# A two-headed streaming mixer layer: order of the second stage's last two bodies

## What was changed

It does three things. VectorE's `o_done` no longer goes where its `out` token stands: it is held until the next `done` token, which stands behind `keep_w`, or until the next `o_scaled`. The loads of the combined weights move from SyncE's queue to ScalarE's, with the same waits. And the place of `x12`, empty in bodies 15 and 16, is filled: in body 15 with three of the six pieces of block 16's `x10` (which leave the end of body 14), in body 16 with three pieces of output product. Since a round can now end after one that was begun later, the signals count rounds by the order in which they end (`FULL_NO`), the banks as before by the order in which they begin.

```diff
 DVE_BODY = """
-    zc:0 masked:1 -mixed:x10 -low:1 even:0 keep_w:1 mixed:x12 -bonus:0 out -r ...
+    zc:0 masked:1 -mixed:x10 -low:1 even:0 keep_w:1 done mixed:x12 -bonus:0 out -r ...
-    out masked:2 zc:1 decay out even:1 keep_w:2 normed:0 ... out masked:3 zc:2
+    out masked:2 zc:1 decay out even:1 keep_w:2 done normed:0 ... out masked:3 zc:2
-    clamp:0 even:2 mixed:x0 keep_w:3 clamp:1 low:0 out ...
+    clamp:0 even:2 mixed:x0 keep_w:3 done clamp:1 low:0 out ...
-    -td masked:4 zc:3 beta a mixed:x8 strict:0 out strict:1 even:3 keep_w:4 normed:1 ...
+    -td masked:4 zc:3 beta a mixed:x8 strict:0 out strict:1 even:3 keep_w:4 done normed:1 ...
 """.split()
...
+        elif name == "done":
+            yield "done", None
...
         elif e + 2 > LAST and name in XROUNDS:
-            if name != "x12":
+            if name != "x12" or e == LAST:
                 for _ in range(n):
                     yield "room", None
+            elif e + 1 == LAST:
+                yield from script_jobs("x10", arg, LAST, n)
+        elif e + 2 == LAST and token == "x10" and n == 4:
+            yield from script_jobs(name, arg, LAST, 1)
...
+            if job == "done":
+                jobs += held
+                held = []
+                continue
...
             while arg >= -1 and todo and todo[0][0] <= marks[arg]:
-                late.append(todo.pop(0)[2:])
+                unit = todo.pop(0)[2:]
+                if unit[0] == "o_done":
+                    held.append(unit)
+                    continue
+                if unit[0] == "o_scaled":
+                    late += held
+                    held = []
+                late.append(unit)
...
+def full_order():
+    ends = {}
+    for n, (job, arg) in enumerate(j for jobs in PE_JOBS for j in jobs):
+        if job == "piece":
+            ends[arg[:2]] = n
...
+    return sorted(ROUND_KEYS, key=ends.get)
+
+FULL_NO = {key: n for n, key in enumerate(full_order())}
...
-            def get_tw(i):
-                if i == 0:
-                    sp.wait_ge(d_full.sem, d_full.at(ROUND_NO[LAST, "x10"], 1))
-                    sp.wait_ge(ow_ok.sem, 2 * KT)
...
-                sp.dma_start(t_hi[i], c["tw_d"][i, 0]).then_inc(*ow_in[i].up(0))
-                sp.dma_start(t_lo[i], c["tw_d"][i, 1]).then_inc(*ow_in[i].up(0))
...
+            def get_tw(i):
+                if i == 0:
+                    act.wait_ge(d_full.sem, d_full.at(FULL_NO[LAST, "x10"], 1))
+                    act.wait_ge(ow_ok.sem, 2 * KT)
...
+                act.dma_start(t_hi[i], c["tw_d"][i, 0]).then_inc(*ow_in[i].up(0))
+                act.dma_start(t_lo[i], c["tw_d"][i, 1]).then_inc(*ow_in[i].up(0))
```

More of the change, by code:

```diff
@@ L1331 @@
 DVE_BODY = """
[L1332 to L1335, removed]
+    zc:0 masked:1 -mixed:x10 -low:1 even:0 keep_w:1 done mixed:x12 -bonus:0 out -r -bonus:1 next:0 join_o:1 lor_low mixed:x4
+    out masked:2 zc:1 decay out even:1 keep_w:2 done normed:0 next:1 mixed:x6 join_o:2 gated:0 out masked:3 zc:2
+    clamp:0 even:2 mixed:x0 keep_w:3 done clamp:1 low:0 out unit:0 unit:1 next:2 join_o:3 k_prime mixed:x2 out
+    -td masked:4 zc:3 beta a mixed:x8 strict:0 out strict:1 even:3 keep_w:4 done normed:1 rkk next:3 join_o:4 gated:1
     kappa out
@@ L1420, in opening_jobs @@
                 name, _, arg = token.partition(":")
-                if name not in STEP + AHEAD + POST + ("out", "td"):
+                if name not in STEP + AHEAD + POST + ("out", "done", "td"):
                     yield from script_jobs(name, arg, b, int(n or 1))
@@ L1528, in side_program @@
         done.append(jobs)
-    done.append([j[2:] for j in todo])
+    done.append(held + [j[2:] for j in todo])
     return done
@@ L1552 @@
 ROUND_KEYS = list(ROUND_NO)
+def full_order():
[3 more added lines that the diff above has]
+            ends[arg[:2]] = n
+        elif job == "out":
+            ends["out", arg[0], arg[1] // 6] = n
+        elif job in ("xs", "kn", "bs"):
+            ends.update({(arg, job + str(k)): n for k in range(2)})
+        elif job == "rank":
+            ends.update({(arg[0], r % arg[1]): n for r in ("lw%d", "la%d")})
+        elif job == "centre":
+            ends.update({(job, arg, k): n for k in range(2)})
+        elif job == "variance":
+            ends[job, arg] = n
+    return sorted(ROUND_KEYS, key=ends.get)
+FULL_NO = {key: n for n, key in enumerate(full_order())}
 AT = {}
@@ L1558 @@
 EARLY = ("x12", "x4", "x6")
-assert [ROUND_NO[0, r] for r in EARLY] == [0, 1, 2]
+assert [ROUND_NO[0, r] for r in EARLY] == [FULL_NO[0, r] for r in EARLY] == [0, 1, 2]
 def rwkv_phase(nc, t, c):
@@ L1893, in get_ow @@
                 if j == 0:
-                    m = ROUND_NO[LAST - 1, "x10"]
+                    m = FULL_NO[LAST - 1, "x10"]
                     sp.wait_ge(d_full.sem, d_full.at(m, 1))
@@ L1901, in get_npost @@
             def get_npost():
-                m = ROUND_NO[LAST, "x10"]
+                m = FULL_NO[LAST, "x10"]
                 sp.wait_ge(d_full.sem, d_full.at(m, 1))
@@ L1911, in fetch @@
                 if tile >= 2:
-                    sp.wait_ge(d_full.sem, d_full.at(ROUND_NO["out", tile - 2, 1], 1))
+                    sp.wait_ge(d_full.sem, d_full.at(FULL_NO["out", tile - 2, 1], 1))
                 sp.dma_start(m_c[:, slot, 0], t["mg"][b][:, i]).then_inc(*mc_in[slot].up(n))
@@ L1969, in _ @@
                     "blocks_in": blocks_load, "inverse_back": inverse_back, "get_ow": get_ow, "fetch": fetch,
-                    "put_y": put_y, "get_pair": get_pair, "get_tw": get_tw}
+                    "put_y": put_y, "get_pair": get_pair}
             for j in range(STREAMS):
@@ L2104, in claim @@
                     released(ROUND_KEYS[m - NBANK])
-                return bank_of(key), m
+                return bank_of(key), FULL_NO[key]
             def product(out, lhs, rhs, first, last):
@@ L2119, in piece @@
                 n = tiles(b) * P
-                out, m = bank_of((b, r)), ROUND_NO[b, r]
+                out, m = bank_of((b, r)), FULL_NO[b, r]
                 if h == 0 and third == 0:
@@ L2361, in project_out @@
                 h, sixth = n // 6, n % 6
-                m = ROUND_NO["out", tile, h]
+                m = FULL_NO["out", tile, h]
                 out = bank_of(("out", tile, h))
@@ L2435, in load_h @@
                 n = tiles(b) * P
-                act.wait_ge(d_full.sem, d_full.at(ROUND_NO[b - 2, "x10"], 1))
+                act.wait_ge(d_full.sem, d_full.at(FULL_NO[b - 2, "x10"], 1))
                 act.dma_start(hT[:, b % 2, :, :, 0:n], t["hT"][b][:, :, :, 0:n]).then_inc(*h_in[b % 2].up(b // 2 - 1))
@@ L2440, in pair_of @@
                 n = tiles(b) * P
-                act.wait_ge(d_full.sem, d_full.at(ROUND_NO[b, r], 1))
+                act.wait_ge(d_full.sem, d_full.at(FULL_NO[b, r], 1))
                 return bank_of((b, r))[:, 0:2 * n].rearrange("p (g t) -> p g t", g=2)
@@ L2585, in centred @@
             def centred(tile):
-                act.wait_ge(d_full.sem, d_full.at(ROUND_NO["centre", tile, 1], 1))
+                act.wait_ge(d_full.sem, d_full.at(FULL_NO["centre", tile, 1], 1))
                 for k in range(2):
@@ L2594, in deviation @@
                 need_ln_set()
-                act.wait_ge(d_full.sem, d_full.at(ROUND_NO["variance", tile], 1))
+                act.wait_ge(d_full.sem, d_full.at(FULL_NO["variance", tile], 1))
                 act.activation(out[:, :], out[:, :], ACT.Ln, bias=const(K_GN)).then_inc(*gr_ok.up(tile))
@@ L2619, in split_out @@
                 if j % KT == 0:
-                    m = ROUND_NO[LAST, ("x6", "x2")[h]]
+                    m = FULL_NO[LAST, ("x6", "x2")[h]]
                     act.wait_ge(d_full.sem, d_full.at(m, 1))
@@ L2666, in out_squares @@
                 tile, h = arg
-                act.wait_ge(d_full.sem, d_full.at(ROUND_NO["out", tile, h], 1))
+                act.wait_ge(d_full.sem, d_full.at(FULL_NO["out", tile, h], 1))
                 if tile:
@@ L2675, in out_squares @@
                                accum_out=st[:, tile % 2, h:h + 1]).then_inc(*os_ok.up(tile))
+            def get_tw(i):
+                if i == 0:
+                    act.wait_ge(d_full.sem, d_full.at(FULL_NO[LAST, "x10"], 1))
+                    act.wait_ge(ow_ok.sem, 2 * KT)
+                elif i == 2:
+                    act.wait_ge(op_ok.sem, op_ok.at(LAST, 2))
+                    act.wait_ge(kap_ok.sem, kap_ok.at(LAST, 2))
+                    act.wait_ge(mix_ok.sem, mix_ok.at(LAST, 15))
+                elif i == 3:
+                    act.wait_ge(bonus_out.sem, bonus_out.at(LAST, 3))
+                act.dma_start(t_hi[i], c["tw_d"][i, 0]).then_inc(*ow_in[i].up(0))
+                act.dma_start(t_lo[i], c["tw_d"][i, 1]).then_inc(*ow_in[i].up(0))
             def out_rstd(tile):
@@ L2689, in _ @@
                     "o_ln": o_ln, "o_exp": o_exp, "affine": affine, "k_factor": k_factor, "ow_high": split_out, "o_squares": out_squares, "o_rstd": out_rstd,
```

(10 more changed lines are left out.)

## The computation

```python
h = rms_norm(x, norm_pre)
p = jnp.einsum('btd,dc->btc', h, w_in)             # 3,728 columns
...
o, s_gla = gla_recurrence(q, k, v, log_a, s0)      # first half of the mixer
...
def step(s, inp):                                  # second half, per token
    r_t, w_t, k_t, v_t, kk_t, a_t = inp
    sa = jnp.einsum('bhij,bhj->bhi', s, -kk_t)
    s = s * w_t[:, :, None, :] + sa[..., None] * (kk_t * a_t)[:, :, None, :] \
        + v_t[..., None] * k_t[:, :, None, :]
    return s, jnp.einsum('bhij,bhj->bhi', s, r_t)
...
m = jnp.concatenate([o_gla, o_rwkv], -1)
m = jnp.einsum('btc,cd->btd', m, w_out)
x = x + rms_norm(m, norm_post)
```

## Where the time went without the edit

| What | us |
|---|---|
| median of 3 runs (range) | 2321.36 (2316.69 to 2324.19) |
| the profiled execution's own time | 2315.25 |
| its span in the profile | 2313.5 |
| TensorE busy (share of the span) | 2242.2 (97%) |
| VectorE busy | 1448.1 (63%) |
| ScalarE busy | 1284.4 (56%) |
| GpSimd busy | 578.2 (25%) |

### Profiler output for the unedited kernel

How to read it: one execution, slowest core, us unless ns; L and a number is a source line. 1 busy time by engine, 2 the same in 40 slices (tenths; PEclk the granted TensorE clock), 3 DMA queues, 4 the chain that set the end, 5 groups by cost and what they waited for, 6 DMA issues and landing times. The chain is left out here.

```text
span 2313.5 us, 72365 instructions
## 1 busy us (share of the span) xinstructions
PE 2242.2 (97%) x31109; PEld 1704.8 (74%) x31109; DVE 1448.1 (63%) x2699; ACT 1284.4 (56%) x2757; POOL 578.2 (25%) x1070
## 2 busy tenths in 40 slices
PE   7999999999999998889999999999999998899998
PEld 5777777777777776777888888888888886544443
DVE  6444545444455554567777777777777777456675
ACT  8355555555555544645666666666666664343333
POOL 0000000000000000355555555555566565000000
PEclk9999999999999999999999999999999999999999
DMA  6212222222333331222222333232223234666675
GB/s 245 69 56 70 80 79 89 79 79 90 105 108 117 101 101 50 52 59 70 72 72 78 83 87 87 78 81 67 72 82 87 84 88 141 204 213 214 223 237 182
DMA packets 217278, 244.62 MB, mean 106 GB/s; under 512 B 110080, under 2 KB 159552, under 8 KB 212608
## 3 DMA queue, kind: packets, MB, share of 16 engines
q1 hardware_dynamic: 211056, 217.44, 30.8%
q10 hardware_dynamic: 5904, 22.55, 2.7%
HBM read 141.83 MB, written 98.10 MB: 104 GB/s over the span
## 5 line engine op out<-in xcount | busy, mean ns | idle before, releaser
L2111 PE MATMUL first<-h,w_hi 128*128 128x256 f16 (+1 forms) x2496 | 419.1, 272 | 0.0
L2070 POOL TENSOR_TENSOR r_inv_tmp<-r_inv 64x30 f32<-64x30 f32 (+14 forms) x480 | 265.8, 554 | 412.8 <-DMA r_inv<-scratch_blocks 376.5
L748 PE MATMUL d<-h,w_hi 128*128 128x256 f16 (+1 forms) x2176 | 351.6, 270 | 0.0
L2111 PE MATMUL first<-h,w_lo 128*128 128x256 f16 (+1 forms) x1248 | 337.8, 272 | 0.0
L748 PE MATMUL d<-h,w_lo 128*128 128x256 f16 (+1 forms) x1088 | 290.6, 270 | 0.0
L2072 POOL TENSOR_TENSOR r_inv<-r_inv,r_inv_tmp 64x30 f32<-64x30 f32 (+14 forms) x480 | 279.7, 583 | 37.6
L2111 PEld LDWEIGHTS first<-h,w_hi 128*128 128x128 f16 x2496 | 237.6, 98 | 50.4 <-issue 18.9
L748 PEld LDWEIGHTS d<-h,w_hi 128*128 128x128 f16 x2176 | 209.5, 98 | 33.6 <-issue 3.9
L2013 POOL MEMSET r_run_s<- 128x128 f16 x1 | 0.2, 204 | 917.9 <-POOLq L390 917.9
L748 PE MATMUL first<-h,w_hi 128*128 128x256 f16 (+1 forms) x1168 | 184.5, 268 | 5.0 <-DVE w_lo L1236 3.1
L2111 PE MATMUL r_d<-h,w_hi 128*128 128x256 f16 (+1 forms) x960 | 158.8, 271 | 0.8 <-DVE carry_s L2742 0.8
(11 more groups left out here) (393 smaller groups left out, 5129.2 us busy)
## 6 DMA issues: line engine op xcount, KB each, us to landing
h<-in_x SPq DMA_DIRECT2D x33, 512.0 KB, 3.7
r_ops<-in_x SPq DMA_DIRECT2D x33, 512.0 KB, 4.2
out_y<-r_ops SPq DMA_DIRECT2D x33, 512.0 KB, 7.4
scratch_hT<-h SPq DMA_DIRECT2D x16, 1024.0 KB, 7.0
h<-scratch_hT ACTq DMA_DIRECT2D x15, 1024.0 KB, 7.1
scratch_mg<-m_hl SPq DMA_DIRECT2D x33, 256.0 KB, 2.0
r_zr<-scratch_zr SPq DMA_DIRECT2D x33, 256.0 KB, 3.5
r_bon<-scratch_bonus SPq DMA_DIRECT2D x33, 256.0 KB, 5.1
```

Of the source, the lines that this page charges most:

```text
L748: mm = pe.matmul(out, lhs(k, a, w), rhs(k, a, w), start=(n == 0), stop=(n == len(terms) - 1))
L2070: step(pool.tensor_tensor(tmp, inv[0:n, 0:u, u:u + 1].to_broadcast([n, u, w]), inv[0:n, u:u + 1, u + 1:32].to_broadcast([n, u, w]), ALU.mult))
L2111: mm = pe.matmul(out, lhs(k, a, w), rhs(k, a, w), start=(m == 0), stop=(m == 3 * KT - 1))
```

## Expected

TensorE was taken to set the time; savings of 3.0 + 1.3 + 1.8 + 1.8, about 7.9 us, less perhaps 0.5 us, gave 7.4 us: 2314 us, between 2307 and 2321.

## On the chip

Change in run time: +0.33%.

The changed kernel takes 2328.39 us (median of 8 runs, 2324.39 to 2330.21) against 2319.28 us for the kernel before, timed beside it (8 runs, 2315.27 to 2324.19): a ratio of 1.0033, 95% interval 1.0021 to 1.0045. By the medians it is slower by 9.1 us; the interval of the ratio is 4.9 to 10.4 us. The two profiled executions lie further apart than the medians, since that of before is one of its quicker runs.

What follows compares the result with a forecast made beforehand.

Steps and rivals of the forecast that it cites:

- What bounds the stretch: Where the change acts, TensorE sets the time: busy almost throughout, never waiting after about 2047 us.
- The spell of 3.09 us behind the last step: TensorE idle ahead of the recurrence's step; putting VectorE's last step of a tile behind keep_w frees about 2.6 us.
- the two gains are one: At the wait for the inverse, TensorE's 2.6 us and the earlier inverse together give about 3 us, not 6.
- The inverse 2 to 4 us earlier, for 3 us: TensorE's 3.67 us wait: without weight loads ahead in SyncE's queue, the inverse comes 2 to 4 us earlier, saving about 3.
- The spell of 1.80 us at the end of block 16's body, with 1.8 us of clock: Holding VectorE's last step saves all 1.80 us of TensorE's idle spell plus about 1.8 us of slow matmuls.
- The adverse way that the prediction named: Later stores delay next tiles' loads and the inverse: waits of 3 to 5 us at three tiles, about 2330 us.
- the chance of 0.06 for slower: The prediction's chance that the whole changed kernel ends slower by over 0.3%.
- The filled gap of 1.32 us: In the last body, three output pieces, about 2.6 us, fill a TensorE wait of 1.32 us, all of it saved.
- The three input pieces moved into body 15, for nothing: Input pieces moved one body earlier stay ahead of the same wait, which VectorE sets: no gain.
- Half a microsecond for DMA issues on ScalarE: Issuing DMAs on ScalarE was to cost perhaps 0.5 us, subtracted from the summed savings.

## Review

### Why the prediction was wrong

The change was forecast to save about 7 us, with 2314 us as the likeliest time; by the medians it costs 9.1 us. The main causes are two, about equal. Moving VectorE's last step of a tile back costs 4 to 5 us: alone on the kernel before it gave 2326.99 us against 2322.09 us (ratio 1.0025, 1.0007 to 1.0042), and with the moved loads beside it 1.0018 (1.0009 to 1.0028). Filling the empty places costs about as much again: with them left empty the changed kernel took 2323.56 us, 4.8 us less. The moved loads give nothing: alone, ratio 0.9994 (0.9982 to 1.0006). No run takes the held step alone out of the full change, so how the two causes act on each other there is not shown.

Three steps of the forecast failed. It put at nothing what the held step does, through its store, to the loads of the first pair of tiles (measured: a new wait of 3.85 us of TensorE in front of them). It put at nothing what three added pieces do to the order in which the accumulation banks come free (measured: 6.6 us). And it credited 3 us to an inverse that in the changed kernel was read back no earlier (measured: 1.4 us later).

**What bounds the stretch.** Right. TensorE sets the time and its work is unchanged; the time came and went as idle spells and as slower matmuls behind them.

**The spell of 3.09 us behind the last step, about 2.6 us of it to be saved: the mechanism right.** With the held step alone TensorE came to that point 2.6 us earlier, counted from the first step of the recurrence in the same body. But the inverse is the next thing that TensorE waits for, and a saving ahead of a wait that another chain ends is worth only as much as that chain gains: the wait behind the inverse grew from 3.67 to 9.54 us. The prediction saw that the two gains are one; it then credited 3 us to the inverse.

**The inverse 2 to 4 us earlier, for 3 us: a failed step.** It went out at 1980.13 us against 1978.93 us. Counted within each trace from the tile's first step, VectorE's multiplication by the weights, the terms are these. The held step put the store back by 2.0 us (5.66 against 3.65 us), near the 2.6 us forecast. The queue was relieved as forecast: the inverse followed the load of `x` ahead of it after 2.42 us instead of 8.80 us. But that load waits for the store to land and followed it after 5.65 us instead of 2.86 us, and the inverse was read back 9.01 us after it was sent instead of 6.01 us. Together the reading back begins 1.4 us later; in the three other traces with the held step and the moved loads it began between 2.1 us earlier and 0.5 us later. The two slower transfers are what the prediction put at nothing: a weight load now leaves ScalarE's queue just ahead of each (1971.46 and 1978.67 us). In all four traces with both parts these two times were 3.30 to 5.65 us and 7.6 to 9.6 us; in the four with one of the parts or neither, 2.86 to 2.88 us and 6.0 to 6.7 us. That the weight loads slow them is read from this order, not tested by itself. With the loads moved alone, both stayed as before, but the loads back of the inverse took 2.33 and 3.93 us to issue, where they took 1.81 and 2.04 us. The Trainium skill, "DMA: Bandwidth & Descriptors", section "Issuing engines are not separate DMA queues", says that DMAs from different engines share the same 16 DMA engines and that issuing from several saves only the time to initiate them. The run with the loads moved alone agrees: the inverse followed the load of `x` after 3.85 us instead of 8.80 us, and the kernel took 2318.55 us against 2319.34 us.

**The spell of 1.80 us at the end of block 16's body, with 1.8 us of clock: the sizes right, what follows left out.** Both were counted as saved; in the changed kernel 1.69 us of the spell stayed. A held step is also let go by the next tile's `o_scaled`. The three added pieces shift the jobs against VectorE's list so that an `o_scaled` comes in the same place, ahead of the mask, and the step runs there at 2036.26 us as it did before. Where the later pieces kept their places, the spell did go, and with the held step alone 1.6 us of slow matmuls with it, as forecast. It was repaid at once: SyncE sends the store and, behind it, the first pair's loads 3.0 us later, counted from the step of the recurrence ahead of them. VectorE, which itself comes there earlier, waits 5.35 us for them ahead of its sums; TensorE stands idle for 3.85 us behind VectorE, and its matmuls up to the pairs take 2.6 us longer, at a granted clock of 0.86 instead of 1.00. The adverse way that the prediction named is near to this: a store that holds the loads and the inverse behind it, with waits of 3 to 5 us at three tiles, for 2330 us. With the held step alone one new wait for loads came, not three. That 2330 us lies near the measured time is luck in part, since about half of the loss comes from the filled place; the chance of 0.06 for slower was too small.

**The filled gap of 1.32 us: right, and the smaller part.** That wait is gone. What was put at nothing, without a reason given, is that the three pieces move every later output round three pieces forward against the tile jobs between them, which share four accumulation banks in rotation. Read from the order of the program, block 16's last variance then needs the bank of an output round that ended three pieces earlier, where six lay between before; the centring behind it likewise. In the trace both wait, 3.42 and 2.79 us, a third spell of 1.98 us follows, and the granted clock over the 20 us from 2060 us is 0.86. That the shift is what costs is shown: the same gap filled with pieces taken from the places just behind it, so that the later order stays, gave 2321.77 us, 6.6 us less. How the loss divides is open. Part of the wait is VectorE standing behind sums that wait for loads: with those sums moved one place back, the spells shrank to 1.94 and 1.55 us, with no gain in time that could be told (ratio 1.0044 to before, 1.0026 to 1.0062).

**The three input pieces moved into body 15, for nothing: right as far as shown.** The wait behind them is 1.90 us for 2.19 us, set by VectorE as before. No run moves them alone.

**Half a microsecond for DMA issues on ScalarE: not shown.** With the loads moved alone the time did not change.

### What to carry to other kernels

An idle spell in front of the bottleneck engine is worth its length only if nothing else ends the next wait later: follow the chain to the wait behind it before adding its microseconds. A job moved back takes along whatever its result releases, here a store and, behind it in an in-order queue, the loads of later work that had arrived in time. And pieces added to a round-robin of shared banks shift every later user; fill a gap with pieces taken from next to it, so that the order of the rest stays.

### What was not expected of the hardware

The same instructions took 55.73 us in one profiled execution and 59.09 us in another in body 15, where traffic is dense; most of the difference stands at two waits of TensorE behind transfers, the last pieces of `w_out` (1.03 against 2.52 us) and the inverse (3.67 against 5.68 us). One profile of a kernel that leans on transfers there prices such a wait to no better than 2 us.
